# Emptying each column step's bank with one engine, ScalarE and VectorE in turn

## The diff under test

Steps are counted by their place in the order ZORD. For an even place ScalarE makes both copies of the bank, for an odd one VectorE does; the second copy waits on the engine's own semaphore for the first. What waited at the end of the stage for all of VectorE's spare work now also waits for all of ScalarE's.

```diff
@@ which engine's count marks a spare bank as emptied
-                use_ends(f, f[0] == "X" and f[3] == 1)
+                use_ends(f, f[0] == "X" and f[3] == 1 or f[0] == "Z" and ZORD.index(f[1]) % 2 == 0)
@@ TensorE before the merge (the same line is added on VectorE and GpSimd)
             e.wait_ge(s_mD, len(EVD))
+            e.wait_ge(s_mA, len(EVA))
@@ ScalarE
-                elif f[0] == "Z":
+                elif f[0] == "Z" and ZORD.index(f[1]) % 2 == 0:
...
                     e.wait_ge(s_mu, END[f])
                     if k1 == 0:
                         e.wait_ge(s_PV, 96)
-                    e.activation(out=zcols(k1)[64:128], in_=zin[64:128, 1, 0:w], func=AF.Copy).then_inc(s_zB)
+                    e.activation(out=zcols(k1)[64:128], in_=zin[64:128, 1, 0:w], func=AF.Copy).then_inc(s_zA)
+                    e.wait_ge(s_zA, ZORD.index(k1) // 2 + 1)
+                    e.activation(out=zcols(k1)[0:65], in_=zin[0:65, 0, 0:w], func=AF.Copy).then_inc(s_mA)
@@ VectorE
-                elif f[0] == "Z":
+                elif f[0] == "Z" and ZORD.index(f[1]) % 2 == 1:
...
-                    e.wait_ge(s_zB, ZORD.index(k1) + 1)
+                    e.wait_ge(s_mu, END[f])
+                    e.wait_ge(s_PV, 96)
+                    e.tensor_copy(out=zcols(k1)[64:128], in_=zin[64:128, 1, 0:w]).then_inc(s_zD)
+                    e.wait_ge(s_zD, ZORD.index(k1) // 2 + 1)
                     e.tensor_copy(out=zcols(k1)[0:65], in_=zin[0:65, 0, 0:w]).then_inc(s_mD)
```

More of the change, by code:

```diff
@@ L321, in build_program @@
         s_mu, s_mA, s_mD = sem("spare_mm"), sem("spare_act"), sem("spare_dve")
-        s_x1w, s_xc, s_zB = [sem("x1_out0"), sem("x1_out1")], [sem(f"xc_in{i}") for i in range(5)], sem("z_lower")
+        s_x1w, s_xc, s_zA, s_zD = [sem("x1_out0"), sem("x1_out1")], [sem(f"xc_in{i}") for i in range(5)], sem("z_lower_act"), sem("z_lower_dve")
         s_wna, s_wg, s_wf, s_wfn = sem("wna_in"), [sem(f"wg_in{i}") for i in range(4)], [sem("wf_in0"), sem("wf_in1")], sem("wfn_ready")
```

## What the kernel has to compute

```python
def _fourier_mix(u):
    """u: (B, S, FOURIER_WIDTH). Real part of orthonormal 2-D DFT over (positions, group channels)."""
    b, s, _ = u.shape
    uf = u.astype(jnp.float32).reshape(b, s, N_FOURIER_GROUPS, FOURIER_GROUP_DIM)
    y = jnp.fft.fft2(uf, axes=(1, 3), norm="ortho").real
    return y.reshape(b, s, FOURIER_WIDTH).astype(u.dtype)
...
    y_na = _neighbourhood_attention(q, k, v, rpb[l]) @ w_na_out[l]
    y_fn = _fourier_mix(u) @ w_fn_out[l] + b_fn_out[l]
    merged = jax.nn.sigmoid(g_a) * y_na + jax.nn.sigmoid(g_b) * y_fn
    x = x + gate1 * (merged @ w_o[l])
```

## Where the time went without the edit

| what | value |
|---|---|
| time, median of 3 runs | 1126.5 us (1123.51 to 1127.44) |
| profiled execution, its own time | 1129.49 us |
| its span, slowest core (core 7) | 1126.9 us |
| spans of the cores | 1114.1 to 1126.9 us |
| busy share of the span | PE 88%, DVE 43%, ACT 36%, POOL 19% |
| mean granted TensorE clock, by core | 0.950 to 0.956 |
| first and last column copy of ScalarE | 391.9 and 432.5 us |
| first and last column copy of VectorE | 392.3 and 432.9 us |

### One profiled run, no edit

The page is one execution under the profiler, slowest core; times in us unless marked ns, Lnnn a source line. Parts: engine busy times, 40 slices in busy tenths (PEclk is TensorE's granted clock), DMA queues, the critical chain, the costliest instruction groups (busy, mean ns, idle before and its releaser), DMA issues.

```text
span 1126.9 us, 17500 instructions; the slowest of 8 cores (1114.1 to 1126.9 us)
## 1 busy us (share of the span) xinstructions
PE 990.5 (88%) x6032; PEld 489.8 (43%) x6032; DVE 486.5 (43%) x934; ACT 404.0 (36%) x704; POOL 212.2 (19%) x166
## 2 busy tenths in 40 slices
PE   1466988878788778999998989999999999999998
PEld 0223434445444554444443544444444444444443
DVE  1146444555665663222222563433443343444433
ACT  2065676556564673222223672111111111111110
POOL 3013113200000001433331456001230132000000
PEclk9989998889998766999999998999999999999999
DMA  9986525874743549101003967004120421000113
GB/s 185 161 162 111 111 75 114 124 166 104 145 91 105 152 125 136 38 19 38 19 1 121 243 209 205 8 1 75 57 94 1 75 69 44 1 1 1 75 76 149
DMA packets 61350, 103.92 MB, mean 92 GB/s; under 512 B 4304, under 2 KB 40272, under 8 KB 61264
## 3 DMA queue, kind: packets, MB, share of 16 engines
q0 software_dynamic: 31856, 32.25, 20.5%
q1 hardware_dynamic: 29408, 70.56, 19.5%
HBM read 122.45 MB, written 12.58 MB: 120 GB/s over the span
## 4 chain that ended last, share of the span: by engine, by line
PE 74%; DMA 7%; ACT 6%; issue 6%; DVE 6%; POOL 1%; ACTq 0%; DVEq 0%; another core or an unknown queue 0%; SPq 0%; POOLq 0%
PE ps_all L609 20%; PE ps_all L625 20%; PE ps_all L592 5%; PE ps_all L557 5%; PE ps_all L559 5%; PE ps_all L487 5%; DMA arena<-w_in 4%; DMA arena<-x 3%; PE ps_all L565 2%; PE ps_all L562 2%; PE ps_all L413 2%; ACT arena L698 2%; PE ps_all L450 2%; DVE arena L914 1%; ACT arena L684 1%
## 5 line engine op out<-in xcount | busy, mean ns | idle before, releaser
L609 PE MATMUL ps_all<-arena 128*128 128x512 bf16 x1024 | 225.3, 381 | 2.2 <-DVE arena L988 2.2
L625 PE MATMUL ps_all<-arena 128*128 128x512 bf16 x1024 | 223.5, 379 | 0.0
L769 ACT ACTIVATE arena<-ps_all 128x512 f32<-128x512 f32 x128 | 76.5, 598 | 344.5 <-PE ps_all L609 342.8
L609 PEld LDWEIGHTS ps_all<-arena 128*128 128x128 bf16 x1024 | 100.4, 98 | 124.6 <-issue 5.0
L625 PEld LDWEIGHTS ps_all<-arena 128*128 128x128 bf16 x1024 | 100.3, 98 | 120.7
L1009 DVE SCALAR_TENSOR_TENSOR arena<-ps_all,arena 128x512 bf16<-128x512 f32 x128 | 88.6, 692 | 146.7 <-ACT arena L769 146.7
L1024 DVE TENSOR_TENSOR arena<-ps_all,arena 128x512 f32<-128x512 f32 x128 | 88.6, 692 | 121.3 <-PE ps_all L625 121.3
L698 ACT ACTIVATE arena<-ps_all 128x640 bf16<-128x640 f32 (+1 forms) x128 | 85.7, 690 | 57.4 <-PE ps_all L450 50.0
L1108 POOL TENSOR_TENSOR arena<-arena 128x1024 bf16<-128x1024 f32 x32 | 75.2, 2362 | 114.2 <-PE ps_all L625 73.6
L876 DVE TENSOR_TENSOR arena<-arena 128x640 bf16<-128x640 bf16 (+3 forms) x144 | 62.5, 444 | 70.5 <-ACT arena L698 68.9
L413 PE MATMUL ps_all<-arena 128*128 128x512 bf16 (+1 forms) x288 | 73.0, 404 | 12.2 <-DVE arena L832 7.0
(11 more groups left out here) (110 smaller groups left out, 1060.8 us busy)
## 6 DMA issues: line engine op xcount, KB each, us to landing
arena<-x SPq DMA_DIRECT2D x50, 512.0 KB, 7.3
arena<-w SPq DMA_DIRECT2D x32, 512.0 KB, 3.6
arena<-w_ada POOLq DMA_DIRECT2D x12, 1024.0 KB, 12.7
arena<-w POOLq DMA_DIRECT2D x32, 256.0 KB, 8.5
out<-arena SPq DMA_DIRECT2D x16, 512.0 KB, 2.6
arena<-w_in POOLq DMA_DIRECT2D x14, 512.0 KB, 20.9
scr_rows<-arena SPq DMA_DIRECT2D x32, 128.0 KB, 2.4
arena<-scr_rows SPq DMA_DIRECT2D x16, 256.0 KB, 2.7
```

What stands on the lines that cost most here:

```text
L609: ins = e.matmul(bank(n % 4), lhsT=W1q[qt % 2][:, kc, fc * 128:(fc + 1) * 128], rhs=h2T[:, kc, tb * 512:(tb + 1) * 512], start=(kc == 0), ...
L625: ins = e.matmul(bank(4 + n % 4), lhsT=aTq[i % 2][:, fc, tl * 128:(tl + 1) * 128], rhs=W2q[qt % 2][:, fc, hc], start=(fc == 0), stop=(fc = ...
L769: e.activation(out=sqf[n % 2], in_=bank(n % 4), func=AF.Square).then_inc(s_sqf)
```

## A guess before measuring

A ring of hand-offs between TensorE, VectorE and ScalarE was taken to bound the woven column steps. Saving 2 to 3.5 us of waiting, less about 1 us for delayed exps, left some 2 us: 1124.3 us, range 1119.5 to 1129.5.

## On the chip

New time over old: 1.0031, so close to no change.

Over 12 runs of each, the kernel with the change takes 1131.9 us and the kernel before 1128.47 us (medians). The ratio is 1.0031, 95% interval 1.0016 to 1.0045: slower by about 3.5 us (1.8 to 5.1). Five runs were in the chip's slow state (three of the 12 after, two of the 12 before), and the ratio leaves them out. The prediction had been a gain of some 2 us.

The account below looks back on a forecast made before the run.

Parts of the forecast that it names:

- a ring of hand-offs: In the 44 us of woven column steps, hand-offs between TensorE, VectorE and ScalarE bind the items, not one engine's work.
- The turn of a bank: Column steps: matmuls, copies and hand-offs of one bank, 1.73 us before; afterwards about 1.64 on ScalarE, 1.72 on VectorE.
- the own wait: Second copy of a step: an engine waiting for its own first copy likely pays about what the hand-off cost.
- the double queueing: Column steps: a bank held up by its copies' places in two engines' orders; its removal saves 2 to 3.5 us.
- VectorE's next multiplication no longer stands behind a wait for ScalarE's copy: VectorE's order in the column steps: its 3.8 us wait for ScalarE's copy no longer holds up the next multiplication.
- The way to 1131 us: 17 even steps: ScalarE's second copies, 6.5 us, mostly land in the scores-exp loop, little waiting goes; slower given 0.19.
- A TensorE that waits less may be granted more clock: TensorE in the column steps: less waiting may raise its granted clock and add to the gain; no size given.
- All that follows inherits the difference: After the column steps: everything is bound by TensorE and inherits the gain of some 2 us.

## Review

### Why the prediction was wrong: VectorE's queue

The main cause of the slower time: in the odd steps both copies of a bank now stand in VectorE's order behind a multiplication that waits for its exp, one after the other, where ScalarE used to make the first copy in that very time. From the end of a step's matmuls to the end of its last copy, the odd steps take 1.84 us against 1.44 before. "The stretch" below is the time from the first column matmul to the first matmul of the merge, a mean of the eight cores: it grew from 45.8 to 48.6 us. When only VectorE's copies were moved ahead of that multiplication, with all else of the change left in, the 1.84 us fell to 1.26, the stretch from 48.6 to 39.2 us, and the time from 1.0031 of before to 0.9948. Moved ahead in the kernel before, VectorE's copies gave 45.8 to 41.9 us. So with the copies behind the multiplication the change costs 2.7 us of stretch, and with them ahead of it the change gives 2.7 us. Of the 2.7 us lost, 1.1 are TensorE's idle time and 1.6 are longer matmuls at a lower granted clock.

Point by point:

- *The stretch is bound by a ring of hand-offs and no engine is full.* Right. After the change too, TensorE is not busy for 14.3 of 48.6 us, and 2.7 us of the loss arise inside the stretch. The Trainium skill, "TensorE: Matmul & The Clock Gate", section "Architectural detail: the array is 16× 32×32, not 1× 128×128", says that ScalarE's and VectorE's queues are strictly first in, first out. The trace agrees: VectorE sat idle for 0.97 us before its multiplication at 409.52 us while, from 409.04, the bank that its next copies wanted was full.
- *The turn of a bank hardly changes: 1.64 us on ScalarE, 1.72 on VectorE, matmuls and hand-offs counted.* Less the 0.58 us of matmuls and some 0.15 to the next ones, that is 0.91 and 0.99 us up to the last copy. Measured were 1.05 and 1.84. The durations were right (0.38 twice, 0.43 and 0.42), and so was the own wait, 0.09 us on ScalarE and 0.10 on VectorE. What was missing is the time in the queue: 0.87 us on VectorE before the first copy starts, of which it is busy with the items for 0.41. I had taken the turn from a step whose copies found both engines free.
- *What goes is the double queueing, the place of a bank's copies in two engines' orders, worth a quarter to a half of the 7.5 us that the column matmuls wait for VectorE.* This is the step that failed. Of the two queues one was cheap: ScalarE's copy ran while VectorE was waiting or multiplying. What was removed was an overlap and not a second wait. The column matmuls of the slowest core waited 10.3 us afterwards against 7.7, with 9.4 of them for VectorE's second copy. And since TensorE fills the two banks in turn, the 0.4 us that the even ones gained went into lying empty (1.17 us in place of 0.60).
- *VectorE's next multiplication no longer stands behind a wait for ScalarE's copy.* The wait for ScalarE's copy, 3.8 us, did go, but it brought nothing: on the slowest core the multiplication waits for the exp for 12.2 us in the stretch, against 11.1 before.
- *The way to 1131 us: ScalarE's second copies between two exps; about 1 us of it was in the sum.* That the time came out near 1131 us is a coincidence; the reason was another. With ScalarE's half of the change alone (both copies of the even banks, the odd ones as before) the stretch was 45.3 us against 45.8 before, and the time 1.0007 of before (0.9991 to 1.0024), so no cost of it is seen by itself.
- *A TensorE that waits less may be granted more clock.* Here TensorE waited more and was granted less: its idle part grew by 1.1 us, the granted clock of the stretch fell from 0.62 to 0.56, and the same matmuls took 1.6 us more. The sum of the idle time doesn't settle the clock, though, as the table at the end shows.
- *All that follows inherits the difference.* Right: from the end of the stretch to the end of the span it is 691.5 us before and 691.6 after.

The interval of the measured ratio (1.0016 to 1.0045) holds the 2.7 us of the stretch, 1.0024 of the time; whether the other 0.8 us are anything is open.

### What to carry to other kernels

Before a piece of work is moved from one in-order engine to another, look at what stands ahead of it in the new queue and what that waits for: idle time of an engine is of use only to what is next in its order. If buffers are taken in turn, a split that makes one turn shorter and the other longer can be a loss even where their mean stays as it was (1.44 us before, 1.45 after). Try the hand-over together with the place in the order; here, in us of the stretch, either moved by itself gave +2.7 and -4.0, and both together -6.7.

### What the runs showed of the hardware

In this stretch the granted clock went with the waiting and added to the differences. The four matmuls of a column step take 0.38 us where the granted clock is full (2.4 GHz) and 0.58 to 0.62 at 0.50 (1.2 GHz), and TensorE goes back and forth between the two: on core 7 before the change the clock was 0.50 from 390 to 399 us, 1.00 from 400 to 402 and 0.50 from 403 to 406. Means over the eight cores, by how long TensorE was not busy:

| kernel | not busy, us | granted clock | busy, us | stretch, us |
|---|---|---|---|---|
| engines swapped | 15.9 | 0.55 | 34.4 | 50.3 |
| the change | 14.3 | 0.56 | 34.2 | 48.6 |
| VectorE's half of the change alone | 14.2 | 0.61 | 33.2 | 47.5 |
| the change, no wait for the own first copy | 14.0 | 0.63 | 32.6 | 46.6 |
| before | 13.2 | 0.62 | 32.6 | 45.8 |
| before, VectorE's copy ahead | 12.9 | 0.78 | 29.0 | 41.9 |
| ScalarE's half of the change alone | 12.8 | 0.64 | 32.6 | 45.3 |
| the change, VectorE's copies ahead | 11.7 | 0.82 | 27.4 | 39.2 |

From the change to the last row, TensorE's idle time is 2.6 us less and its busy time for the same matmuls 6.8 us less: more than two thirds of the 9.4 us stand in shorter matmuls at the higher clock. The sum of idle time alone doesn't set the clock. At 12.8 and 12.9 us idle it was 0.64 and 0.78, with 3.5 us of busy time between the two, and the cores of one execution differ as well (0.54 to 0.69 in the kernel before). Which waits cost the clock was not taken apart. The Trainium skill, "TensorE: Matmul & The Clock Gate", section "A second HAM failure mode: psum-queue depth-cycling", describes another kernel, with matmuls of 512 columns, in which cycling through PSUM banks leaves frequent small gaps between groups of matmuls and the clock swings between its two levels. The traces show the like for these matmuls of 128 columns, with 0.53 to 0.85 granted per core over this stretch against 1.00 on core 7 from 700 to 1120 us, where its matmuls run without a break.

A second thing: an engine that waits on its own semaphore for its own last copy paid here what a hand-off between two engines pays. ScalarE's second copy starts 0.09 us after its first ends and VectorE's 0.10 (medians). In the kernel before, with VectorE idle, its copy started 0.10 us after ScalarE's had ended (431.12 to 431.22 us on core 7). With the second copy cut to 64 partitions and the wait left out, the gaps were 0.02 and 0.03 us.
